# Half rows for the second tile's norm one per pair of gate chunks, and other ring slots for the first output weights

## The edit

`nstat` is yielded once per pair for pairs 1 to 16, in place of twice per pair for pairs 1 to 8; there are 16 of them in both. The order of the slots in the ring's rotation becomes 2, 3, 0, 1, 6, 7, 4, 5, and the output chunks go by it: those of even `c` to 2, 3, 0, 1 and those of odd `c` to 6, 7, 4, 5. The chunks `vb` keep their slots.

```diff
@@ steps
         yield ("w", u + 1, 5)
         yield ("w", u, 4)
-        if tt == 0 and 1 <= u <= 8:
-            yield ("nstat", 2 * u - 2)
-            yield ("nstat", 2 * u - 1)
+        if tt == 0:
+            yield ("nstat", u - 1)
     if tt == 0:
         yield ("nspread",)
@@
-SLOT_ORDER = (2, 3, 6, 7, 0, 1, 4, 5)
+SLOT_ORDER = (2, 3, 0, 1, 6, 7, 4, 5)
@@ place_chunks
             if name[1:] == (0, 0):
                 holder[6] = holder[7] = ("sums", tt)
                 holder["5b"] = ("gate", tt)
+            slot = ((2, 3, 0, 1), (6, 7, 4, 5))[name[1] % 2][name[2]]
+        elif name[0] == "vb":
             slot = ((2, 3, 6, 7), (0, 1, 4, 5))[name[1] % 2][name[2]]
         else:
             slot = SLOT_ORDER[place[tt] % 8]
```

## The computation

```python
h = rmsnorm(x, norm_gain[l])
proj = h @ w_in[l]                     # (B,S,N_IN), D_MODEL = 2048
(q_a, k_a, v_a, z_a, u_b, v_b, z_b, q_c, z_c, gates) = jnp.split(proj, split_idx, axis=-1)
o_a = windowed_gqa_sink(...) * jax.nn.silu(z_a)
o_b = chunked_spatial_gating(...) * jax.nn.silu(z_b)
o_c = memory_cross_attention(...) * jax.nn.silu(z_c)
g_a, g_b, g_c = jnp.split(jax.nn.sigmoid(gates), N_BRANCH, axis=-1)
merged = (o_a @ w_br_a[l]) * g_a + (o_b @ w_br_b[l]) * g_b + (o_c @ w_br_c[l]) * g_c
x = x + merged @ w_out[l]
return rmsnorm(x, final_gain)
```

## Where the time went without the edit

| what | value |
|---|---|
| time, median of 3 | 2605.98 us (2600.81 to 2606.35) |
| profiled execution | 2606.55 us, span 2605.0 us on core 5 |
| spans of the 8 cores | 2590.8 to 2605.0 us, granted clock 0.988 to 0.992 |
| TensorE (PE) busy | 2541.6 us, 98% of the span |
| PE, waits for ScalarE's eviction L1072 | 22.3 us in 8 waits, longest 3.8 us |
| PE, waits for weights (DMA RG<-wall) | 14.1 us in 2 waits, longest 7.5 us |
| ScalarE, the squares of `nstat` (L1104) | 16, median 1053 ns and 190 ns for reading the sum; idle before 8 of them, on DMA AR<-xr, 39.3 us |
| DMA RG<-wall, 512 KB | median 6.3 us from issue to landing |

### Profiler output for the unedited kernel

One profiled execution on the slowest core, in us unless ns is written; L12 is line 12 of the kernel. 1 busy time (PEld: TensorE's weight loads), 2 busy tenths in 40 slices (PEclk: granted clock), 3 DMA queues, 4 the chain that ended last, 5 costly groups with the idle time before them and its releaser, 6 DMA issues.

```text
span 2605.0 us, 36018 instructions; the slowest of 8 cores (2590.8 to 2605.0 us)
## 1 busy us (share of the span) xinstructions
PE 2541.6 (98%) x12221; PEld 1187.5 (46%) x12221; DVE 1189.6 (46%) x1948; ACT 770.6 (30%) x1428; POOL 221.2 (8%) x421
## 2 busy tenths in 40 slices
PE   7999999988999999999999999999999999999998
PEld 3455544433444444444444455444444444444443
DVE  6246633355744444444351077217774444444424
ACT  3235434333332121221121165333333211212113
POOL 1010100000000100001010000000000010000100
PEclk8999999989999999999999999999999999999999
DMA  9858773455455555556888755444544555554584
GB/s 205 176 95 151 141 169 79 81 123 120 81 86 82 82 84 83 81 82 93 228 199 159 177 97 106 82 73 83 88 78 81 88 83 82 84 82 81 90 203 161
DMA packets 87361, 292.99 MB, mean 112 GB/s; under 512 B 9744, under 2 KB 10128, under 8 KB 85392
## 3 DMA queue, kind: packets, MB, share of 16 engines
q0 software_dynamic: 60048, 201.75, 47.8%
q1 hardware_dynamic: 27136, 88.94, 10.9%
HBM read 472.45 MB, written 19.92 MB: 189 GB/s over the span
## 4 chain that ended last, share of the span: by engine, by line
PE 94%; DMA 4%; ACT 1%; issue 1%; DVE 1%; POOL 0%; SPq 0%; DVEq 0%; ACTq 0%; POOLq 0%
PE ps L635 54%; PE ps L861 35%; DMA AR<-xr 1%; DMA RG<-wall 1%; PE ps L768 1%; PE ps L786 1%; DMA OT<-xs 1%; PE ps L776 1%; PE ps L806 1%; PE ps L815 1%; ACT AR L1104 0%; PE ps L838 0%; DVE hT L1153 0%; ACT GN L1072 0%; POOL RG L1555 0%
## 5 line engine op out<-in xcount | busy, mean ns | idle before, releaser
L861 PE MATMUL ps<-hT,RG 128*128 128x512 bf16 x2496 | 593.7, 384 | 22.3 <-ACT GN L1072 22.3
L635 PE MATMUL ps<-hT,RG 128*128 128x512 bf16 (+1 forms) x2368 | 546.0, 378 | 2.0 <-ACT AR L1049 0.9
L635 PE MATMUL ps<-OT,RG 128*128 128x512 bf16 x2048 | 496.5, 382 | 14.1 <-DMA RG<-wall 14.1
L1555 POOL DMA_DIRECT2D RG<-wall x408 | 216.3, 532 | 2270.0 <-PE ps L635 1231.2
L861 PEld LDWEIGHTS ps<-hT,RG 128*128 128x128 bf16 x2496 | 245.6, 99 | 320.7 <-issue 38.1
L635 PEld LDWEIGHTS ps<-hT,RG 128*128 128x128 bf16 x2368 | 230.8, 98 | 254.8 <-issue 3.8
L635 PEld LDWEIGHTS ps<-OT,RG 128*128 128x128 bf16 x2048 | 201.4, 98 | 260.0 <-issue 21.4
L861 PE MATMUL ps<-PER,RG 128*128 128x512 bf16 x1248 | 294.5, 379 | 0.0
L1084 ACT ACTIVATE GN<-GN 128x512 f32<-128x512 f32 x206 | 129.8, 630 | 480.3 <-DVE GN L1450 480.2
L635 PE MATMUL ps<-RG,hT 128*128 128x512 bf16 x1008 | 225.6, 381 | 0.0
L1450 DVE TENSOR_TENSOR GN<-ps,GN 128x512 f32<-128x512 f32 x138 | 95.4, 691 | 279.0 <-PE ps L861 238.8
(11 more groups left out here) (187 smaller groups left out, 1752.1 us busy)
## 6 DMA issues: line engine op xcount, KB each, us to landing
RG<-wall POOLq DMA_DIRECT2D x312, 512.0 KB, 6.3
RG<-wall POOLq DMA_DIRECT2D x64, 384.0 KB, 4.9
GN<-row SPq DMA_DIRECT2D x32, 512.0 KB, 5.7
OT<-xr SPq DMA_DIRECT2D x16, 1024.0 KB, 20.7
y<-OT SPq DMA_DIRECT2D x30, 512.0 KB, 4.1
OT<-xs SPq DMA_DIRECT2D x8, 1024.0 KB, 11.7
AR<-xr SPq DMA_DIRECT2D x16, 512.0 KB, 4.7
RG<-wall POOLq DMA_DIRECT2D x32, 256.0 KB, 4.1
```

What stands on the lines that cost most here:

```text
L635: ins = pe.matmul(psb(b, n), lhsT=lhsT, rhs=rhs, start=(i == 0), stop=(i == total - 1))
L861: ins = pe.matmul(psb(b, 512), lhsT=lhsT, rhs=rhs, start=(k == 0 and i in (1, 2, 5)), stop=(k == 7), skip_group_check=True)
L1555: pool.dma_start(out=chunk(n)[:, 0:w], in_=wall[row * 128:(row + 1) * 128, 0:w]).then_inc(landed[SLOT_OF[n]], 16)
```

## Expected

TensorE was taken to bound the kernel, so a change pays only where it waits or runs at a lower clock. Sum: 2606 - 34 + 1 - 0 = 2573 us; predicted 2572 us, range 2564 to 2580.

## On the chip

New time over old: 0.9879, so faster.

| | before | after |
|---|---|---|
| time, median | 2604.43 us (2600.81 to 2606.35, 4 runs) | 2572.49 us (2571.2 to 2573.34, 4 runs) |
| ratio, 95% interval | | 0.9879 (0.9861 to 0.9896) |
| slowest core of the profiled execution | core 5, 2605.0 us, clock 0.988 | core 5, 2569.7 us, clock 0.994 |
| PE, waits for ScalarE's gate eviction (its copy of a finished group out of `ps`) | 22.3 us in 8 waits | none |
| PE, waits for a weight chunk | 14.1 us in 2 waits | 12.1 us in 2 waits |

The change takes 32 us off, 1.2%. Lines of the kernel after are one higher than before in every engine's program (L1072 is now L1073).

A forecast was written before the change was run, and what follows sets the result against it.

The forecast's parts named there:

- The size of the gain: Pairs 1 to 8 of tile 0: 527 matmuls in 137 us against 699 in tile 1, so minus 34 us.
- The lower clock after each wait: Pairs 1 to 8 of tile 0: TensorE restarts at the lower clock after each wait; mean granted clock 0.91 against 1.00.
- The square that stays: Tile 0: one square of 1.2 us per pair stays for ScalarE; TensorE expected to wait for none.
- The strongest way to slower: Single fetches still arrive late in all 16 pairs, 67 us against 34: 2640 us; chance of slower 0.01.
- One microsecond for the last square: Tile 0: the last square, now right before the spread of the norm, may cost 1 us.
- The slots: End of branch projections: waits of 6.61 and 7.5 us are for a branch chunk, still behind two loads; 0 expected.
- The `vb` chunks: These chunks get two slots one attention step later, still a step ahead of use: 0.

## Afterwards

### Why the prediction was right

**The cause.** The time fell from 2604.43 to 2572.49 us because, in pairs 1 to 8 of tile 0, ScalarE no longer stands idle in its in-order list while the second half row of a pair is fetched. Before, that fetch was issued only when the first square was done, ScalarE was idle before the second square (4.5 us in pair 3, 39.3 us in all 8), its next gate eviction came late, and TensorE waited for it, 22.3 us in 8 waits, and after 6 of these ran on for a while at the lower of its clocks. With the half rows one per pair and the slots as before, the kernel took 2573.27 us, against 2605.73 us of the kernel before beside it. With the second fetch taken away, and both squares left together in the pairs, it took 2572.69 us: so it was the fetch and not the squaring.

**The size of the gain: right.** The prediction counted matmuls in 137 us: 527 with the fetches, 699 in the like stretch of tile 1 without them, so 34 us lost. The kernel after does 702 in that window, 34 us again; the medians moved by 32 us. That the time itself, 2572.49 us, lies within 1 us of the forecast of 2572 us is luck in part: the sum started from 2606 us where the median of the kernel before is 2604.43 us, it came to 2573 us and not to 2572 us, and it took off 33 us in all. Counting matmuls mattered: the waits alone would have given 22 us, and the 12 us of lower clock that follow them would have been missed. The Trainium skill's page "TensorE: Matmul & The Clock Gate", Part 1, has 512-column matmuls start 426.7 ns apart at 1.2 GHz and 215.7 ns apart at 2.4 GHz. The trace agrees: in the kernel before, the 16 matmuls of the last branch chunk, which followed a wait of 6.61 us, took 5.66 us, with weight loads 0.43 us apart in the first part of them; in the kernel after, in pair 3, a group of eight starts 1.73 us after the one before it, 0.216 us a matmul. Two of the slow weight loads:

```profile
1241.18 0.15 PEld L635 LDWEIGHTS ps<-OT,RG 128*128 128x128 bf16 x1 [0.28 <-issue]
1241.60 0.15 PEld L635 LDWEIGHTS ps<-OT,RG 128*128 128x128 bf16 x1 [0.28 <-issue]
```

**The lower clock after each wait: wrong in two of eight.** The prediction said that TensorE restarts at the lower clock after each wait. In the kernel before, 16 matmuls took 5.01 to 6.55 us behind six of the waits, but 3.61 us behind the other two, of 1.82 and 1.95 us, and the clock granted from 521 to 538 us and from 608 to 623 us, where these lie, was 1.00. Three of the eight:

```profile
528.56 3.61 PE L861 MATMUL ps<-hT,RG 128*128 128x512 bf16 x16 [1.82 <-ACT GN L1072]
...
544.94 5.22 PE L861 MATMUL ps<-hT,RG 128*128 128x512 bf16 x16 [3.68 <-ACT GN L1072]
...
614.70 3.61 PE L861 MATMUL ps<-hT,RG 128*128 128x512 bf16 x16 [1.95 <-ACT GN L1072]
```

The sum was not touched, since it counted matmuls in the whole stretch and did not price the waits one by one.

**The square that stays: right, and its rival wrong.** The prediction said that one square of 1.2 us per pair would make TensorE wait for nothing, though pairs 9 to 16 now have one too. TensorE is busy without a gap from 521 to 800 us on the slowest core. The strongest way to slower, single fetches that all come late, did not happen: ScalarE is idle before none of the 16 squares.

**One microsecond for the last square: not needed.** The last square now stands right before the root for the norm. VectorE waited 3.9 us for it at 711 us, but TensorE did not wait. The term of 1 us measures 0.

**The slots: right, for the reason given.** The prediction said that the two waits of 6 to 7.5 us near the end of each tile's merge gates are for a branch chunk of 256 KB and not for the output weights, and that it stays the third of three loads issued together, whichever output quarters go ahead of it. With the new slots alone the kernel took 2606.01 us, a ratio of 1.0003 (0.9992 to 1.0014). In the kernel after, the wait of tile 0 is 6.12 us where it was 6.61, and over the eight cores the two waits come to 10.9 to 13.9 us in sum, where they came to 10.7 to 14.1 us. Issuing the branch chunk before the other two nearly halved the waits (12.1 to 6.6 us in sum) and took the time to 2561.24 us. So the slots were given to weights that nobody was waiting for. The Trainium skill's page "DMA: Bandwidth & Descriptors", section "Two DMAs through the same engine are not ordered", says that descriptors in one queue of one DMA engine start in order. The trace agrees as far as it can show it: the chunk took 9.6 us to land as the third, and 6.5 us as the first, when the two behind it took 10.3 us.

**The `vb` chunks: right.** In each tile the slots of two of them now come free one attention step later, and those of two others one step earlier. On no core of the kernel after does TensorE wait for any weight chunk but the two branch chunks, so the later slots cost it nothing.

### What to carry to other kernels

A wait put into the list of an in-order engine delays all that stands behind it: when an engine fetches its own side work one buffer at a time, put at most one piece of it between two things that others wait for, so that each fetch has the whole interval to land. Price a stall of TensorE by matmuls done per microsecond against an undisturbed stretch, since the lower clock after it can add half as much again. Before moving slots or loads about, read from the operands which chunk the waiting matmul needs, and look at which loads were issued ahead of it.

### What was not expected of the hardware

A small load that goes out first of three is still slow to land: 256 KB took 6.5 us with two loads of 512 KB issued right behind it, against a median of 4.1 us for all loads of that size in the kernel before. That the two behind it are the reason was not tried apart: a load of 512 KB issued 5.2 us ahead of it, which took 6.1 us to land, was also still under way for the first 1 us.

Whether a gap of TensorE is followed by the lower clock does not go by the gap's length alone in these traces. After 2.40 us of waiting, in the kernel before at 561.64 us, 16 matmuls took 5.30 us; after 2.77 us, with the branch chunk issued first, 16 matmuls took 3.61 us. On core 5 with the new slots alone, 16 matmuls took 5.01 us after a wait of 3.49 us and 3.61 us after one of 3.46 us. What tells these apart was not tried. It also shows between cores: core 5 of that run had 17.7 us of waits for the eviction, six of the eight with 3.61 us behind them, at a mean clock of 0.994 and a span of 2586.7 us, where core 0 had 21.7 us at 0.989 and 2603.3 us.
